# Cross-attention of prompt and samples: order of the items and stages of the softmax pipeline

### What is the reference?

```python
def cross_attn(h, k, v, w_q, w_o):           # 4 heads of 512, 256 memory tokens
    nb, t, _ = h.shape
    q = (h @ w_q).reshape(nb, t, N_XHEADS, XHEAD_DIM)
    s = jnp.einsum('bthd,bmhd->bhtm', q, k).astype(jnp.float32) * (XHEAD_DIM ** -0.5)
    p = jax.nn.softmax(s, axis=-1).astype(v.dtype)
    o = jnp.einsum('bhtm,bmhd->bthd', p, v).reshape(nb, t, N_XHEADS * XHEAD_DIM)
    return o @ w_o

def layer(x, mk, mv, ...):
    u = x @ w_in
    a_out, new_pool = pool_mixer(u[..., :D_POOL], ...)
    b_out, new_re, new_im = ssm_mixer(u[..., D_POOL:], ...)
    mix = jnp.concatenate([a_out, b_out], axis=-1) @ w_out
    h = layer_norm(ALPHA * x + mix, ln1_g, ln1_b)
    h = layer_norm(ALPHA * h + cross_attn(h, mk, mv, w_q, w_o), ln2_g, ln2_b)
    f, new_conv = conv_ffn(h, conv_buf, w_gate, w_up, conv_w, conv_b, w_down)
    y = layer_norm(ALPHA * h + f, ln3_g, ln3_b)
...
# prompts: 4 of 2048 tokens, keys and values mem_prompt @ w_k, @ w_v
# samples: 128 of 4 tokens, each with cached keys and values of 256 x 2048
```

### What does the change do?

The list of items takes a new order: the 36 prompt items are spread evenly among the 64 sample items (a prompt item ahead of about every second one). On VectorE the maximum of item i, the scaling of item i-1 and the copy of item i-2 now stand in one turn of the loop, where before the maximum and the scaling of item i and the copy of item i-1 did. On TensorE the transposes are those of item i-2 (before i-1), the products with the values those of item i-3 (before i-2), and ScalarE's copy follows. The loads keep their order, and their buffers' last users are taken from the new list.

```diff
@@ -327,17 +327,23 @@
     for k in KV_REST:
         t_kv[k] = tiles.new(drains=2)
     t_q = [[tiles.new() for _ in BLOCKS] for _ in range(16)]
-    att = [(128, 128 * t, h, None) for t in range(8) for h in range(NH)]
-    att += [(2, 1024, h, None) for h in range(NH)] + [(4, None, h, q) for q in range(16) for h in range(NH)]
+
+    att_p = [(128, 128 * t, h, None) for t in range(8) for h in range(NH)] + [(2, 1024, h, None) for h in range(NH)]
+    att_s = [(4, None, h, q) for q in range(16) for h in range(NH)]
+    att = []
+    for k, item in enumerate(att_s):
+        att += att_p[len(att) - k:-(-len(att_p) * (k + 1) // len(att_s))] + [item]
     NA = len(att)
+    assert NA == len(att_p) + len(att_s)
+    last_of = {item[3]: i for i, item in enumerate(att)}
     t_s, t_pt, t_o = {}, {}, {}
-    for i in range(NA + 2):
+    for i in range(NA + 3):
         if i < NA:
             t_s[i] = tiles.new(drains=2)
-        if 0 <= i - 1 < NA:
-            t_pt[i - 1] = tiles.new(B_BF + (i - 1) % 2)
         if 0 <= i - 2 < NA:
-            t_o[i - 2] = tiles.new()
+            t_pt[i - 2] = tiles.new(B_BF + i % 2)
+        if 0 <= i - 3 < NA:
+            t_o[i - 3] = tiles.new()
     t_wo = [[tiles.new() for _ in BLOCKS] for _ in range(16)]
     plan_ln(1)
     t_g, t_up, t_dn = {}, {}, {}
@@ -412,7 +418,7 @@
     for b in range(8):
         plan_load("main", j, ("q", b), KC, 256, t_q[2 * b + 1][2]); j += 1
     for q in range(16):
-        i_last = 36 + 4 * q + 3
+        i_last = last_of[q]
         plan_load("main", j, ("sk", q), KC, NMEM, t_s[i_last]); j += 1
         plan_load("main", j, ("sv", q), 2, D, t_o[i_last]); j += 1
     for b in range(8):
@@ -685,27 +691,27 @@
                         rhs = w_view["sk", q][:, 4 * h + dc, :]
                     ins = pe.matmul(out=bank(t)[0:n, 0:NMEM], lhsT=lhs, rhs=rhs, start=(dc == 0), stop=(dc == 3))
                 ins.then_inc(*fill(t))
-            if 0 <= i - 1 < NA:
-                n = att[i - 1][0]
-                t = t_pt[i - 1]
+            if 0 <= i - 2 < NA:
+                n = att[i - 2][0]
+                t = t_pt[i - 2]
                 pe.wait_ge(*free(t))
-                pe.wait_ge(*sig.at("p_norm", i - 1))
+                pe.wait_ge(*sig.at("p_norm", i - 2))
                 for mt in range(2):
-                    ins = pe.transpose(out=bank(t)[:, mt * 128:mt * 128 + n], in_=PB[(i - 1) % 4][0:n, 0, mt * 128:(mt + 1) * 128],
+                    ins = pe.transpose(out=bank(t)[:, mt * 128:mt * 128 + n], in_=PB[(i - 2) % 4][0:n, 0, mt * 128:(mt + 1) * 128],
                                        identity=IDB[0:n, 0:n])
                 ins.then_inc(*fill(t))
-            if 0 <= i - 2 < NA:
-                n, c0, h, q = att[i - 2]
-                t = t_o[i - 2]
+            if 0 <= i - 3 < NA:
+                n, c0, h, q = att[i - 3]
+                t = t_o[i - 3]
                 V = VV if q is None else w_view["sv", q]
                 if q is not None and h == 0:
                     pe.wait_ge(*w_ready(("sv", q)))
                 pe.wait_ge(*free(t))
-                pe.wait_ge(*drained(t_pt[i - 2]))
+                pe.wait_ge(*drained(t_pt[i - 3]))
                 for dc in range(4):
                     for mt in range(2):
                         ins = pe.matmul(out=bank(t)[:, dc * 128:dc * 128 + n], lhsT=V[:, mt, (4 * h + dc) * 128:(4 * h + dc + 1) * 128],
-                                        rhs=PB[(i - 2) % 4][:, 1, mt * 128:mt * 128 + n], start=(mt == 0), stop=(mt == 1))
+                                        rhs=PB[(i - 3) % 4][:, 1, mt * 128:mt * 128 + n], start=(mt == 0), stop=(mt == 1))
                 ins.then_inc(*fill(t))
         pe.wait_ge(*drained(t_o[NA - 1]))
         linear("wo", KC, 16, OT, t_wo)
@@ -1227,26 +1233,31 @@
 
         residual(0, t_out)
         layer_norm(0)
-        for i in range(NA + 1):
+        for i in range(NA + 2):
             if i < NA:
                 n = att[i][0]
                 t, S_ = t_s[i], SM[i % 4]
+                if i >= 4:
+                    dve.wait_ge(*sig.at("p_norm", i - 4))
                 dve.wait_ge(*full(t))
                 dve.reduce_max(out=S_[0:n, 0:1], in_=bank(t)[0:n, 0:NMEM], axis=AX.X).then_inc(*drain(t))
                 dve.wait_ge(*drained(t, 1))
                 ts(S_[0:n, 1:2], S_[0:n, 0:1], -1.0, ALU.mult).then_inc(*sig.up("neg_max", i))
-                dve.wait_ge(*drained(t, 2))
-                dve.reciprocal(out=S_[0:n, 3:4], in_=S_[0:n, 2:3]).then_inc(*sig.up("rsum", i))
-                dve.wait_ge(*sig.at("rsum", i))
-                ts(PB[i % 4][0:n, 0, :], PB[i % 4][0:n, 0, :], S_[0:n, 3:4], ALU.mult).then_inc(*sig.up("p_norm", i))
             if 0 <= i - 1 < NA:
                 n = att[i - 1][0]
-                t = t_pt[i - 1]
+                t, S_ = t_s[i - 1], SM[(i - 1) % 4]
+                dve.wait_ge(*drained(t, 2))
+                dve.reciprocal(out=S_[0:n, 3:4], in_=S_[0:n, 2:3]).then_inc(*sig.up("rsum", i - 1))
+                dve.wait_ge(*sig.at("rsum", i - 1))
+                ts(PB[(i - 1) % 4][0:n, 0, :], PB[(i - 1) % 4][0:n, 0, :], S_[0:n, 3:4], ALU.mult).then_inc(*sig.up("p_norm", i - 1))
+            if 0 <= i - 2 < NA:
+                n = att[i - 2][0]
+                t = t_pt[i - 2]
                 dve.wait_ge(*full(t))
-                if i - 1 >= 4:
-                    dve.wait_ge(*full(t_o[i - 5]))
-                dve.tensor_copy(out=PB[(i - 1) % 4][:, 1, :].rearrange("p (t k) -> p t k", t=2)[:, :, 0:n],
-                                in_=bank(t)[:, 0:256].rearrange("p (t k) -> p t k", t=2)[:, :, 0:n]).then_inc(*drain(t))
+                if i - 2 >= 4:
+                    dve.wait_ge(*full(t_o[i - 6]))
+                dve.tensor_copy(out=PB[(i - 2) % 4][:, 1, :].rearrange("p (t k) -> p t k", t=2)[:, :, 0:n],
+                        in_=bank(t)[:, 0:256].rearrange("p (t k) -> p t k", t=2)[:, :, 0:n]).then_inc(*drain(t))
         residual(1, t_wo)
         layer_norm(1)
```

### What did one profiled run look like?

How to read it: one execution, slowest core, us unless ns; L and a number is a source line. 1 busy time by engine, 2 the same in 40 slices (tenths; PEclk the granted TensorE clock), 3 DMA queues, 4 the chain that set the end, 5 groups by cost and what they waited for, 6 DMA issues and landing times.

```text
span 2406.1 us, 36054 instructions; the slowest of 8 cores (2384.4 to 2406.1 us)
## 1 busy us (share of the span) xinstructions
PE 1913.1 (80%) x12844; PEld 1159.5 (48%) x12844; DVE 1120.7 (47%) x2266; ACT 599.6 (25%) x1259; POOL 345.4 (14%) x379
## 2 busy tenths in 40 slices
PE   4988511799977976445994999899999999999970
PEld 1443300456654643223651665566665665666640
DVE  4953688623382034332449334434333333334468
ACT  1121410421142133222114333132132032032024
POOL 1122633113310000111330000000000000000150
PEclk9999865799998987555996999999999999999995
DMA  8712100487795312999502442443333343442423
GB/s 137 112 29 45 45 1 9 100 184 131 134 152 99 71 36 45 170 169 173 90 13 41 71 71 49 64 73 68 67 71 70 71 71 69 73 71 59 71 42 149
DMA packets 55310, 196.13 MB, mean 82 GB/s; under 512 B 6432, under 2 KB 11424, under 8 KB 53600
## 3 DMA queue, kind: packets, MB, share of 16 engines
q0 software_dynamic: 44608, 165.64, 41.1%
q1 hardware_dynamic: 10528, 28.18, 3.5%
HBM read 343.81 MB, written 15.49 MB: 149 GB/s over the span
## 4 chain that ended last, share of the span: by engine, by line
PE 64%; DMA 12%; DVE 11%; issue 8%; ACT 3%; POOL 1%; DVEq 0%; ACTq 0%; POOLq 0%; SPq 0%
PE psb L729 27%; PE psb L609 16%; PE psb L745 10%; PE psb L449 4%; DMA ws<-kTs 3%; DVE TS L1004 3%; PE psb L628 2%; DMA WIS<-w_in_s 2%; DMA ws<-vs 2%; DMA ws<-w_down 2%; DMA p_mem_v<-STG 1%; DVE RT L1004 1%; PE psb L484 1%; PE psb L485 1%; DVE RT L1323 1%
## 5 line engine op out<-in xcount | busy, mean ns | idle before, releaser
L729 PE MATMUL psb<-AT,ws 128*128 128x364 bf16 (+1 forms) x4128 | 645.2, 318 | 9.9 <-DVE GS L1269 9.9
L729 PEld LDWEIGHTS psb<-AT,ws 128*128 128x128 bf16 x4128 | 402.3, 97 | 252.1 <-issue 11.1
L745 PE MATMUL psb<-ACTG,ws 128*128 128x364 bf16 (+1 forms) x2112 | 340.7, 322 | 31.5 <-DVE RT L1004 23.3
L745 PEld LDWEIGHTS psb<-ACTG,ws 128*128 128x128 bf16 x2112 | 207.0, 99 | 164.4 <-issue 43.8
L1004 DVE TENSOR_TENSOR RT<-RT,psb 128x364 f32<-128x364 f32 x336 | 158.5, 528 | 207.2 <-PE psb L745 157.0
L609 PE MATMUL psb<-AT,ws 128*128 128x364 bf16 (+1 forms) x1440 | 228.5, 321 | 16.4 <-ACT BTt L933 14.2
L609 PEld LDWEIGHTS psb<-AT,ws 128*128 128x128 bf16 x1440 | 141.5, 98 | 103.1 <-issue 19.4
L1274 DVE CAST UE<-psb 128x364 bf16<-128x364 f32 x88 | 43.1, 531 | 254.9 <-PE psb L729 254.9
L1254 DVE SCALAR_TENSOR_TENSOR CA<-GE,CW,CA 128x128 f32<-128x128 f32 (+3 forms) x264 | 135.9, 570 | 53.6 <-ACT CA L982 48.7
L881 ACT ACTIVATE LNT<-RT 128x1090 f32<-128x1090 f32 x48 | 53.4, 1113 | 340.2 <-DVE RT L1004 224.0
L1235 DVE TENSOR_REDUCE SM<-psb 4x1 f32<-4x256 f32 (+2 forms) x100 | 41.3, 413 | 181.9 <-PE psb L686 181.4
(11 more groups left out here) (246 smaller groups left out, 2354.8 us busy)
## 6 DMA issues: line engine op xcount, KB each, us to landing
ws<-w_gate POOLq DMA_DIRECT2D x22, 1024.0 KB, 8.5
ws<-w_up POOLq DMA_DIRECT2D x22, 1024.0 KB, 8.9
ws<-w_down POOLq DMA_DIRECT2D x40, 512.0 KB, 5.4
ws<-kTs POOLq DMA_DIRECT2D x16, 1024.0 KB, 16.3
ws<-vs POOLq DMA_DIRECT2D x16, 1024.0 KB, 13.5
RT<-xr SPq DMA_DIRECT2D x4, 2180.0 KB, 22.7
yT<-RT SPq DMA_DIRECT2D x8, 1090.0 KB, 4.6
ws<-w_out POOLq DMA_DIRECT2D x8, 1024.0 KB, 11.7
```

The source lines that it names most:

```text
L729: ins = pe.matmul(out=bank(t)[:, 0:c1 - c0], lhsT=W[:, kc, (f % 2) * 128:(f % 2) * 128 + 128], rhs=AT[:, kc, c0:c1], start=(kc == 0), stop ...
L745: ins = pe.matmul(out=bank(t)[:, 0:c1 - c0], lhsT=W[:, fl, (mo % 2) * 128:(mo % 2) * 128 + 128], rhs=ACTG[gi % 2][:, fl, c0:c1], start=(fl ...
```

### What were the times without the change?

| | us |
|---|---|
| median of 3 runs | 2411.23 |
| profiled execution: time | 2407.6 |
| its span (slowest of 8 cores) | 2406.1 |
| PE busy in the span | 1913.1 (80%) |
| DVE busy | 1120.7 (47%) |
| ACT busy | 599.6 (25%) |
| scores of the attention (L686), first to last start | 857.2 to 1124.3 |

### What did the forecast say?

Attention was taken as bound by items in the prompt half, then by sample loads, which stay the limit when mixed. Loads starting 73 us earlier minus a 4 us longer tail gave 69 us less: 2342 us, range 2330 to 2362 us.

### Did it help?

Change in run time: -3.1%.

The changed kernel takes 2334.83 us (median of 4 runs, 2330.85 to 2340.28), the kernel before 2410.35 us (median of 4, 2406.98 to 2412.05) on the same chip: a ratio of 0.969, 95% interval 0.9667 to 0.9713, or 75.5 us less. The profiled execution took 2333.61 us, with a span of 2332.1 us. Some executions had four cores at a lower granted clock and took 4 to 10% longer, and no time in this document is taken from them: two of four with the order alone (2500.5 and 2594.1 us), one of four with the softmax alone (2473.1 us) and one of two with half loads (2504.1 us).

What follows compares the result with a forecast made beforehand.

Steps and rivals of the forecast that it cites:

- The main cause: Attention: 36 prompt items, 78 us with DMA engines 0.08 busy, get mixed with samples, so sample loads start earlier.
- a buffer would come free after 14 us, and the train start 73 us earlier: Sample key buffers: sample 0's last scores become item 7 instead of 40, so all 28 loads start 73 us earlier.
- the loads stay the limit at 12.35 us a sample: Mixed attention: loads remain the limit if a sample's 6.25 items take under 12.35 us, 1.98 us an item.
- taking ScalarE's turn out of VectorE's loop leaves about 1.35 us an item: VectorE's softmax loop: 2.17 us holds 0.81 us of waiting for ScalarE; removing it leaves about 1.35 us.
- the tail would cost up to 4 us more: After the last keys: six items and three draining at 1.6 us, before four and two at 2.17; costs 1 to 4 us.
- TensorE at its low clock would need near 1.8 us an item: TensorE in mixed attention: with the low clock on prompt items too, mean near 1.8 us, close to the loads.
- The rival: Key buffers held through six items: 14 to 17 us of load bare per sample, 16.8 us each, 2415 us; no separate chance.

Runs made afterwards that it cites:

- the softmax alone: The changed kernel with the old item order, keeping the spread softmax and the later transposes and values: 2379.5 us, ratio 0.9895 to the kernel before.

### Why was the prediction right, and where its terms were off?

The forecast was 2342 us with a range of 2330 to 2362 us, and 69 us less than before; measured were 2334.83 us and 75.5 us less.

**The main cause: the prompt items now run under the samples' loads. Right.** Before, the DMA engines stood almost idle through the 36 prompt items (busy share 0.08), and then TensorE waited for the keys of 14 of the 16 samples, 58.2 us in all; now they are busy for 0.99 of the attention, which takes 199 us in place of 273, while each engine's busy time in it is the same to about 1 us. The keys of the third sample are issued 11.0 us after the first scores in place of 86.7, and the train of loads from there to the first w_o load takes 171.3 us, where it took 169.1. With the new order alone the kernel went from 2404.9 to about 2349 us. With the samples first and the prompt behind them, where the loads start just as early, it took 2382.5 us against about 2330 us when mixed, so that the start alone is not the gain.

**That a buffer would come free after 14 us, and the train start 73 us earlier. Right, slightly small.** It was 11.0 us and 75.7 us, since the first items ran faster than the 2 us assumed.

**That the loads stay the limit at 12.35 us a sample. Right.** A sample's keys followed the last sample's by 12.33 us. With half of each load left out a sample took 8.64 us and the kernel 2274.9 us, where the full loads would give about 2330. The clock of TensorE rose too in that run, to 0.97, but even at 0.50, as with the order alone, its work was 1.7 us an item, 10.7 us a sample. So neither TensorE nor the softmax holds the stage. A load of 1 MB is written as bf16 and read as float32, 2 MB: with half of each load left out 16.8 MB less were written (148.86 for 165.64 MB) and 33.6 MB less read from HBM (310.26 for 343.81 MB). So at the 168 GB/s that the changed kernel writes while its items are mixed, about 336 GB/s are read, an estimate from these figures. The Trainium skill, DMA: Bandwidth & Descriptors, section Specifications, gives about 358 GB/s as what HBM grants one core. The trace agrees with a limit of that size: the loads ran at 0.94 of it. The 16 DMA engines were busy all the time as well (1.04), so that these figures do not tell whether the loads are held by HBM or by the engines.

**That taking ScalarE's turn out of VectorE's loop leaves about 1.35 us an item. Right.** VectorE's wait for ScalarE fell from 81.9 to 1.7 us; an item took 1.38 us with half of each load and 1.43 us among the prompt items alone. The forecast had no price for this part by itself. The runs give one: with the old softmax in the new order a sample's 6.25 items took 13.54 us, 2.17 us each, more than its loads, and the kernel about 2349 us, 19 us above what both parts together give. Where the old order is kept, the new softmax is worth 25 us, 0.74 us for each of the 36 prompt items. On top of the new order it is worth the 19 us down to the loads' limit. The two parts alone, 55 and 25 us, come to 80 us where both together give 75; each of the two is known to some 7 us either way, so that this difference is not shown.

**That the tail would cost up to 4 us more, for six items and three of draining in place of four and two. Wrong.** This term of the sum was mis-sized. Behind the last sample's keys stand five items and not six, its own four and one of the two-token halo, and from its first scores to the end of the last products with the values it was 11.1 us in both kernels: the tail of items grew by nothing. Nor did it end the stage in either: the first product with w_o waited for its load to land (2.20 us before, 1.72 us after), with the last items already through, and from the issue of that load to the product it was 17.2 us before and 16.5 us after. Without the 4 us, and with 75.7 for 73 and 2.2 us for the slightly longer train, the stage's 74.2 us come out: 75.7 - 2.2 + 0.7.

**That TensorE at its low clock would need near 1.8 us an item and stand close to the loads. Right in size, and it did not limit.** With the new order and the old softmax TensorE ran at a granted clock of 0.50 through 160 us of mixed items, busy for 126.2 us of them, in which 74 items of 2.17 us pass: 1.7 us an item. In the changed kernel the clock averaged 0.65, with stretches at either level.

**The rival, in which 14 to 17 us of load would stand bare in each sample. It did not come.** The loads did take as long from issue to landing (15.6 us the keys, 14.3 us the values), but at one load each 6.2 us two or three are on the way at once, and TensorE waited for keys no longer than 3.5 us at a time, 30.8 us in all.

### What carries over to other kernels?

Two kinds of work, one that waits for loads and one that needs none, are better mixed than put one behind the other; here an even spread, the only mix that was tried, moved the loads into 76 us in which the DMA engines had next to nothing to do. Then work out whether one load's share of items fits into the load's time: at 13.5 us of items against 12.35 us of loads the old loop cost 19 us, and cutting one engine's wait for another in its own loop, by giving it the next item's step first, is what made it fit. The order of the loads and the number of buffers stayed as they were; the gain came from how early the first reused buffer comes free and from what the engines do meanwhile, so look at both.

### What did the runs show of the hardware that was not expected?

TensorE's granted clock did not follow its busy share in a simple way. In the new order with the old softmax TensorE was busy for 126.2 of 160 us (0.79) and stayed at 0.50, 1.2 GHz; with half of each load it was busy for 100.2 of 120 us (0.83) and had 0.97, near 2.4 GHz; the changed kernel lay between (0.75 busy, 0.65). The busy share is itself partly an effect of the level, since the same matmuls take longer at the lower one, as the rows below show. Ahead of its transposes TensorE waited for VectorE 48 times in the first, 30.7 us in all and up to 0.9 us, and 43 times in the second, 14.7 us in all and up to 0.6 us. Whether these gaps set the level was not tried. In the changed kernel the two levels alternate, as these two groups of four score matmuls, each of one sample item, show in its timeline:

```profile
963.97 0.60 PE L692 MATMUL psb<-ws,BTt 128*4 128x256 bf16 x4
...
968.20 1.01 PE L692 MATMUL psb<-ws,BTt 128*4 128x256 bf16 x4 [3.19 <-DMA ws<-kTs]
```

The group after a wait of 3.19 us for keys takes 1.01 us, the one ahead of it 0.60. The Trainium skill, TensorE: Matmul & The Clock Gate, Part 1, describes such a switch between half and full rate by how busy TensorE has been, and the trace agrees with its two levels. What the low clock cost in the kernels with the loads as their limit was nothing that the runs show, since a sample took 12.33 us with the clock at 0.65 and 12.35 us with it at 0.50.

The rate of the loads seems to depend on the neighbouring core. While all cores load the samples, each of them writes 168 to 170 GB/s at a DMA share of 1.03 or 1.04, in the kernel before and in the changed one. With the samples first the cores finish their loads at different times, and two windows of cores 4 and 5 show what happens when one of them stops:

| window | core 4: DMA share, GB/s | core 5: DMA share, GB/s |
|---|---|---|
| 1040 to 1051 us | 1.02, 165 | 1.01, 170 |
| 1051 to 1060 us | 1.05, 208 | 0.08, 15 |

In the second window cores 6 and 7 both still loaded, at 168 and 175 GB/s. So the DMA engines of core 4 are counted as busy at 165 GB/s as at 208, and a busy share of 1 does not show by itself that the engines are the limit. This points to something that the two cores share; it stands in one execution and was not tried by itself.
